# Two of the four in-place sums of w_down quarters moved from GpSimd to adding SBUF transfers, and the second pair's tiles laid out anew in the ring

### What does this kernel compute?

```python
mix = jnp.einsum('bse,ed->bsd', jnp.concatenate([gla_out, swa_out], axis=-1), w_out[l])
x = layer_norm(ALPHA * x + mix, ln1_g[l], ln1_b[l])
hdn = jnp.square(jax.nn.relu(jnp.einsum('bsd,df->bsf', x, w_up[l])))
ff = jnp.einsum('bsf,fd->bsd', hdn, w_down[l])
x = layer_norm(ALPHA * x + ff, ln2_g[l], ln2_b[l])
```

### What does the change do?

The sums b_row1 and b_row2 are made by DMA transfers from SBUF to SBUF that add to their destination, issued by GpSimd, instead of by GpSimd's own adds; they have their own semaphores. The load over tile b11 also waits for b_row1, whose transfer reads it. In the second pair, tile (3, 0) (b12) now takes the second slot of the ring and (3, 1) (b22) the third; the order in which the four are issued stays (1,0), (3,1), (3,0), (1,1). All loads of the second pair are issued after all four sums of the first.

```diff
-          "bsum_p": ("b_both", "b_row1", "b_diff2", "b_row2")}
+          "bsum_p": ("b_both", "b_diff2")}
...
+        def wdown_order(j):
+
+            return ((j, 0), (j + 2, 1), (j + 2, 0), (j, 1)) if j == 0 else ((j, 0), (j + 2, 0), (j + 2, 1), (j, 1))
...
-                    ring += [("wdn", p, s, *qf) for j in range(2) for qf in ((j, 0), (j + 2, 1), (j + 2, 0), (j, 1))]
+                    ring += [("wdn", p, s, *qf) for j in range(2) for qf in wdown_order(j)]
...
                         h.wait_ge(*at("b_diff2", p, s, j))
+                        h.wait_ge(*at("b_row1", p, s, j))
...
-                done(add(b12, b12, b11, ALU.add), "b_row1", p, s, j)
+                landed(h.dma_start(out=b12, in_=b11, accum_op=ALU.add, max_dma_last_dim=4096), "b_row1", p, s, j)
                 h.wait_ge(*ring_at(("wdn", p, s, j, 1)))
                 h.wait_ge(*at("ps", "m3", p, s, j, 3))
                 done(add(b_spare, b21, b11, ALU.subtract), "b_diff2", p, s, j)
-                yield
                 h.wait_ge(*at("b_diff2", p, s, j))
-                done(add(b21, b21, b22, ALU.add), "b_row2", p, s, j)
+                landed(h.dma_start(out=b21, in_=b22, accum_op=ALU.add, max_dma_last_dim=4096), "b_row2", p, s, j)
...
-                        tiles = [("wdn", p, s, *qf) for j in range(2) for qf in ((j, 0), (j + 2, 1), (j + 2, 0), (j, 1))]
+                        tiles = [("wdn", p, s, *qf) for j in range(2) for qf in wdown_order(j)]
                         for name in tiles[0:4]:
                             ring_load(name, w_down[s * 8 + name[3] * 2 + name[4]], 512)
-                        for _ in bsums(p, s, 0):
-                            ring_load(tiles[4], w_down[s * 8 + tiles[4][3] * 2 + tiles[4][4]], 512)
-                        for name in tiles[5:8]:
-                            ring_load(name, w_down[s * 8 + name[3] * 2 + name[4]], 512)
-                        for _ in bsums(p, s, 1):
-                            ring_load(("wup", p, s + 1, 0), w_up[s * 8 + 8], 128)
+                        bsums(p, s, 0)
+                        for i in (4, 6, 5, 7):
+                            ring_load(tiles[i], w_down[s * 8 + tiles[i][3] * 2 + tiles[i][4]], 512)
+                        bsums(p, s, 1)
+                        ring_load(("wup", p, s + 1, 0), w_up[s * 8 + 8], 128)
```

### What did one profiled run look like?

How to read it: one execution, slowest core, us unless ns; L and a number is a source line. 1 busy time by engine, 2 the same in 40 slices (tenths; PEclk the granted TensorE clock), 3 DMA queues, 4 the chain that set the end, 5 groups by cost and what they waited for, 6 DMA issues and landing times.

```text
span 2702.5 us, 39231 instructions; the slowest of 8 cores (2668.0 to 2702.5 us)
## 1 busy us (share of the span) xinstructions
PE 2569.7 (95%) x13552; PEld 1268.3 (47%) x13552; DVE 1694.9 (63%) x2135; ACT 828.3 (31%) x1633; POOL 575.8 (21%) x420
## 2 busy tenths in 40 slices
PE   6999998999999989989997999999999999999998
PEld 3545674444444434434443577344444444444443
DVE  3643544676856856856547444576677676686648
ACT  2334655342204204204202455433401510511510
POOL 2100000000550560560100000000074065065000
PEclk9999999999999999999998999999999999999999
DMA  9794446635365365265677544742636436436452
GB/s 146 112 120 80 79 80 132 160 63 125 60 139 99 59 132 106 53 131 100 130 136 144 102 80 78 169 132 52 134 75 132 81 75 135 88 68 150 81 140 109
DMA packets 85903, 288.18 MB, mean 107 GB/s; under 512 B 34384, under 2 KB 53456, under 8 KB 54352
## 3 DMA queue, kind: packets, MB, share of 16 engines
q0 software_dynamic: 46464, 211.34, 44.9%
q1 hardware_dynamic: 39248, 74.34, 8.7%
HBM read 467.08 MB, written 23.07 MB: 181 GB/s over the span
## 4 chain that ended last, share of the span: by engine, by line
PE 81%; DVE 7%; issue 4%; DMA 3%; POOL 2%; ACT 2%; DVEq 0%; ACTq 0%; POOLq 0%; SPq 0%
PE psum L423 27%; PE psum L671 26%; PE psum L736 16%; PE psum L765 7%; DVE racc L1049 3%; PE psum L488 2%; POOL wring L1529 2%; DVE racc L1052 1%; ACT racc L796 1%; DMA xreg<-w_down 1%; DMA y<-racc 1%; DVE xreg L1049 1%; DVE rext L1049 1%; DMA rexu<-w_gate 1%; PE psum L656 1%
## 5 line engine op out<-in xcount | busy, mean ns | idle before, releaser
L1049 DVE TENSOR_TENSOR racc<-racc,psum 128x1024 f32<-128x1024 f32 (+1 forms) x368 | 375.8, 1053 | 263.1 <-PE psum L736 121.8
L423 PE MATMUL psum<-xreg,wring 128*128 128x512 bf16 x1792 | 405.0, 384 | 21.6 <-ACT racc L796 17.4
L423 PE MATMUL psum<-wring,xreg 128*128 128x256 bf16 (+1 forms) x2592 | 350.4, 294 | 1.9 <-DVE rexu L1052 1.9
L423 PEld LDWEIGHTS psum<-wring,xreg 128*128 128x128 bf16 x2592 | 250.4, 98 | 93.3 <-issue 15.2
L423 PEld LDWEIGHTS psum<-xreg,wring 128*128 128x128 bf16 x1792 | 174.5, 99 | 231.4 <-issue 38.0
L1000 ACT COPY misc<-psum 128x512 f32<-128x512 f32 x58 | 33.9, 585 | 652.5 <-PE psum L671 645.4
L1529 POOL TENSOR_TENSOR wring<-wring 128x1024 bf16<-128x1024 bf16 x96 | 218.6, 2307 | 11.7 <-DVE spare L1049 11.5
L671 PE MATMUL psum<-xreg,spare 128*128 128x512 bf16 x928 | 219.2, 379 | 0.0
L671 PE MATMUL psum<-xreg,wring 128*128 128x512 bf16 x928 | 209.8, 379 | 0.0
L736 PE MATMUL psum<-spare,xreg 128*128 128x512 bf16 x768 | 178.8, 393 | 20.7 <-DVE racc L1049 14.6
L1049 DVE TENSOR_TENSOR spare<-wring 128x1024 bf16<-128x1024 bf16 (+1 forms) x186 | 171.4, 925 | 38.6 <-PE psum L736 20.1
(11 more groups left out here) (152 smaller groups left out, 3443.8 us busy)
## 6 DMA issues: line engine op xcount, KB each, us to landing
wring<-w_up POOLq DMA_DIRECT2D x64, 1024.0 KB, 9.4
wring<-w_down POOLq DMA_DIRECT2D x60, 1024.0 KB, 8.8
wring<-w_gla POOLq DMA_DIRECT2D x26, 1024.0 KB, 9.4
racc<-x_own SPq DMA_DIRECT2D x16, 1024.0 KB, 13.8
y<-racc SPq DMA_DIRECT2D x15, 1024.0 KB, 4.2
rext<-r_saved SPq DMA_DIRECT2D x12, 1024.0 KB, 6.2
xreg<-xT_prev POOLq DMA_DIRECT2D x16, 512.0 KB, 23.6
xreg<-xT_own POOLq DMA_DIRECT2D x16, 512.0 KB, 18.7
```

Of the source, the lines that this page charges most:

```text
L423: ins = h.matmul(out, lhsT=lhs(kc), rhs=rhs(kc), start=kc == 0, stop=kc == 15)
L1049: return h.tensor_tensor(out, in0, in1, op)
```

### What were the times without the change?

| | |
|---|---|
| time, median of 3 | 2695.76 us (2693.39 to 2697.62) |
| profiled execution, its own time | 2704.23 us |
| its span on the slowest core (core 5) | 2702.5 us |
| spans of the eight cores | 2668.0 to 2702.5 us |
| TensorE matmul busy | 2569.7 us (95%) |
| VectorE busy | 1694.9 us (63%) |
| GpSimd busy | 575.8 us (21%) |
| GpSimd DMA queue | 211.34 MB, 44.9% of 16 engines' span |
| granted TensorE clock of core 5 | 0.984 |

### What happened to the run time?

Change in run time: -0.53%.

| | before | after |
|---|---|---|
| time, median of 17 runs each | 2699.32 us | 2685.15 us |
| ratio, 95% interval | | 0.9947 (0.9928 to 0.9967) |
| profiled execution, its own time | 2704.23 us | 2690.19 us |
| span of the slowest core (core 5 in both) | 2702.5 us | 2688.7 us |
| GpSimd busy | 575.8 us | 388.6 us |

What follows compares the result with a forecast made beforehand. TensorE was taken to bound the kernel where the change acts, in the six w_down stages. The terms 19 + 30 - 12 gave 37 us saved, of which 34 were kept: 2662 us predicted, range 2640 to 2706.

Steps and rivals of the forecast that it cites:

- The wait of m7: First pair's last product in each w_down stage: its wait for b_row2 goes, saving 16 us and about 3 us of stretch.
- The price of the transfer: The adding transfer, which had no row, was priced like a 1 MB w_down load: 8.8 us, an estimate.
- The danger named: Adding transfer takes 20 us rather than 9, holding up m6 and m7; six stages lose 45 us: 2741 us; slower 0.17.
- The second pair's m3: Late start and stretch of m3 in the w_down stages: estimated 30 us before, 12 us staying after the change.
- How many adds stand between b_diff1 and m3: Second pair: VectorE must still add two products after b_diff1, so some 2 us per stage stay, 12 in all.
- What b_diff1 waits for: Second pair's b_diff1 tiles, loaded at 1146 and 1149, land near 1170, 3 us earlier; TensorE arrives 2.8 us earlier.
- The clock: Fewer idle gaps may lower the granted clock, so 34 of the 37 us saved were kept.

### Why was the prediction too high?

The main cause of the outcome: the two adding transfers end the wait of the first pair's last product (m7), worth 23 us per core, but the 18 us that were to be saved at the second pair's m3 did not come; m3 lost 7 us more than before (31.0 instead of 24.3). VectorE empties the PSUM banks that m3 writes to only behind b_diff1, whose tiles now land later against the products: b_diff1 begins 9.1 us after the second pair's first product instead of 7.7, in the mean. With b_diff1 moved behind those adds, m3's loss was 1.3 us. Predicted were 2662 us, measured 2685 (ratio 0.9947, 14 us faster).

- **The wait of m7, right.** It was to go and to give 19 us, 16 of waiting and 3 of slower matmuls. TensorE's loss in the first pair fell from 35.0 to 12.0 us per core: 17.0 of the 23.0 are m7's wait, 5.5 its slower matmuls, the rest a shorter wait of m6. b_diff2 now starts as m3 ends, and the second transfer lands at 1142.6 for an m7 wanted at 1145.2. The first transfer alone does not do it: with the second sum put back on GpSimd, VectorE's add beside it took 9.33 instead of 2.28 us, and m7 waited 2.4 us, nearly as before.
- **The price of the transfer, right.** It was taken as 8.8 us from the weight loads; it measured 8.7. The danger named, a transfer of 20 us, did not come.
- **The second pair's m3, wrong; this is the step that failed.** Its loss was to fall from 30 us to 12, 2 us a stage. The mean of the cores was 24.3 before and rose to 31.0; on core 5, from which the estimate came, it was 30.8 and rose to 43.3. The fall did not follow from the prediction's own figures: it had b_diff1's tiles 3 us earlier and TensorE 2.8 us earlier, which leaves b_diff1 as late against the products as before. From 1170, with b_diff1's 3.5 us and the 4.9 us that lay between its end and m3, m3 starts at 1178.4; it is wanted when m5 ends, at 1173.1 if that comes 2.8 us earlier. That is 5.3 us late, nearly the 5.4 of before. Three things were missed:
  - *How many adds stand between b_diff1 and m3.* 2 us a stage were left for them. m3 asks for all four of its banks at once, so all four adds of m2 must be over: m3 starts 4.9 us after the end of b_diff1, before the change and after it. With b_diff1 moved behind those adds, the changed kernel took 0.9807 of before, and m3's loss was 1.3 us.
  - *What b_diff1 waits for.* Its landing was forecast well (1170 on the old time line, 1163.5 on the new one, whose stage starts 6.9 us earlier). But in the mean of all stages and cores the products came 3.8 us earlier and b_diff1 only 2.4: the second transfer, 8.7 us, goes ahead of three loads in one queue. With that transfer cut to an eighth, b_diff1 began 4.4 us earlier against the products.
  - *The other engine.* b_diff1 was taken as a fixed length. It took 2.29 us alone, and beside GpSimd's b_both up to 7.4 in the kernel before and up to 5.8 in the changed one. In both, b_both's tile lands first, so b_both has begun when b_diff1's tiles are there. The overlap is thus not new (b_diff1 took 4.4 us in the mean before, 3.6 after), but it could have been ended: with the old slots for the second pair, and all else as changed, b_both's tile lands last, b_diff1 takes 2.29 us, m3's loss is 12.7 us, and the time was 0.9878 of before (2660 to 2671 us). So the new layout, a part of the change that the sum gave no price, costs about 0.7%, 18 us. Of the 2.15 us by which b_diff1 then ends earlier, 1.29 are its length; the other 0.86 are earlier landings, which no run explains.
- **The clock, wrong in sign.** 3 us were held back for a lower clock with fewer gaps. Core 5's granted clock stayed (0.984, then 0.985), and the slower products stood behind gaps: m7 took up to 8.75 instead of 7.07 us after its wait in the kernel before, and 7.07 in all 48 cases (six stages on eight cores) without it. m3 ran at a mean granted clock of 0.80 after an idle time of 4.7 us, 1.7 us longer than at full clock. Per core these slower products lost 11 us before and 8.3 after.

The sum as the traces have it: -23.0 + 6.8 = -16 us, beside -14 measured. With b_diff1 moved behind m2's adds in both kernels the change is worth 0.9913, 23 us, which is m7's part alone.

### What carries over to other kernels?

When one wait is taken away, work out the next one from what it waits for all told: here the product needed its operand and all four PSUM banks, and the adds that empty them stood behind the operand's add on the same engine. When a product and its operand both come earlier by as much, its wait stays. Where VectorE and GpSimd both add tiles in SBUF, as here, time them as one engine, and see to it that the one that TensorE waits for starts first; bringing the other's tile in earlier can cost more than it gives. A sum moved to the DMA queue is not free either: what is queued behind it lands later.

### What did the runs show of the hardware?

- An add on VectorE with both inputs in SBUF and one on GpSimd hardly run side by side. b_diff1 took 2.29 us alone; where its tiles came early it took 6.12, GpSimd's four adds having begun 4.4 us earlier, ending 2.16 us after the last of them; started 0.04 us ahead, it took 2.29 and GpSimd's four took 10.52 instead of 8.35. VectorE's difference of two quarters of the left operand took 9.33 beside GpSimd's b_row2 instead of 2.28. The Trainium skill, SBUF — State Buffer, section "Who interferes with whom", says that a VectorE instruction with two inputs in SBUF contends with a GpSimd instruction that reads SBUF, and that the order of issue decides which one blocks; these rows agree. They also show b_diff1 held up until all four of GpSimd's adds were over, and not only the one under way. That was not always so: in the changed kernel's second stage on core 5, b_diff1 took 2.39 us in the middle of b_both's adds, which then took 10.43. What decides between the two stays open.
- A transfer of 1 MB from SBUF to SBUF that adds to its destination landed in 8.7 us, much like a weight load of that size with its cast in the kernel before (8.8), and GpSimd spent 1.2 us on issuing it, against 0.5 to 1.0 for a load. In the row of an eighth of it (128 KB) it was 2.8 us:

```profile
wring<-wring POOLq DMA_DIRECT2D x1, 128.0 KB, 2.8
```
